# The narrow expert jobs' first layer with the token rows stationary and the weights moving

**Profile.** The page is one execution under the profiler, slowest core; times in us unless marked ns, Lnnn a source line. Parts: engine busy times, 40 slices in busy tenths (PEclk is TensorE's granted clock), DMA queues, the critical chain, the costliest instruction groups (busy, mean ns, idle before and its releaser), DMA issues.

```text
span 2709.9 us, 44426 instructions
## 1 busy us (share of the span) xinstructions
PE 2577.0 (95%) x15134; PEld 2169.7 (80%) x15135; DVE 1522.6 (56%) x2673; ACT 1145.9 (42%) x1865; POOL 313.2 (12%) x327
## 2 busy tenths in 40 slices
PE   7999989988999997999999999999999999999994
PEld 4366655557888785888888999999999999999994
DVE  5655536775222456767676888874444445445444
ACT  2244324544111334555555666663333333333333
POOL 1000000000000125111111111112112111211211
PEclk9999989999999997999999999999999999999997
DMA  5000010002111475966666888889999999999994
GB/s 147 5 6 6 16 33 16 1 1 71 50 48 43 169 145 126 313 215 217 213 214 214 253 261 253 266 253 307 349 344 337 341 347 334 345 345 335 343 346 157
DMA packets 424966, 527.44 MB, mean 195 GB/s; under 512 B 28116, under 2 KB 334808, under 8 KB 424856
## 3 DMA queue, kind: packets, MB, share of 16 engines
q1 hardware_dynamic: 403816, 464.31, 53.1%
q0 software_dynamic: 20032, 62.11, 9.8%
q10 hardware_dynamic: 1040, 0.00, 0.0%
HBM read 482.23 MB, written 44.14 MB: 194 GB/s over the span
## 4 chain that ended last, share of the span: by engine, by line
PE 58%; DMA 1%; issue 0%; DVE 0%; ACT 0%; POOLq 0%; SPq 0%; POOL 0%; DVEq 0%; ACTq 0%
PE banks L2164 21%; PE banks L2225 17%; PE banks L2176 12%; PE banks L2177 7%; PE banks L2148 1%; DMA acc_rows<-arena,rows 1%; DMA arena<-acc_rows 0%; DMA arena<-h_rows,rows 0%; DVE parts L2432 0%; DVE parts L2415 0%; SPq L2083 0%; DVE arena L2573 0%; POOLq L2109 0%; ACT arena L2404 0%; ACT parts L2306 0%
## 5 line engine op out<-in xcount | busy, mean ns | idle before, releaser
L2164 PEld LDWEIGHTS banks<-arena,arena 128*128 128x128 f32 x5376 | 603.5, 192 | 1.6
L2164 PE MATMUL banks<-arena,arena 128*128 128x128 f32 x5376 | 603.6, 275 | 0.0
L2176 PE MATMUL banks<-parts 128*128 128x512 f32 (+1 forms) x1536 | 497.8, 369 | 7.5 <-issue 7.5
L2225 PE MATMUL banks<-parts 128*128 128x512 f32 x2064 | 479.5, 391 | 0.0
L2225 PEld LDWEIGHTS banks<-parts 128*128 128x128 f32 x2064 | 384.2, 188 | 78.6
L2177 PE MATMUL banks<-parts 128*128 128x256 f32 x1536 | 430.7, 280 | 0.0
L2428 DVE TENSOR_TENSOR parts<-arena,parts 128x1024 fp32r<-128x1024 f32 x264 | 314.5, 1222 | 64.5 <-ACT parts L2299 64.5
L2176 PEld LDWEIGHTS banks<-parts 128*128 128x128 f32 x1536 | 289.1, 188 | 43.7 <-issue 7.9
L2432 DVE TENSOR_TENSOR parts<-arena,parts 128x1024 fp32r<-128x1024 f32 x192 | 233.6, 1222 | 104.2 <-ACT parts L2306 102.2
L2177 PEld LDWEIGHTS banks<-parts 128*128 128x128 f32 x1536 | 290.2, 189 | 0.4
L2461 DVE TENSOR_SCALAR arena<-banks,arena 128x128 f32<-128x128 f32 x336 | 102.0, 345 | 333.9 <-PE banks L2164 330.3
(11 more groups left out here) (336 smaller groups left out, 3392.9 us busy)
## 6 DMA issues: line engine op xcount, KB each, us to landing
arena<-in_w SPq DMA_DIRECT2D x264, 1024.0 KB, 7.8
arena<-in_w SPq DMA_DIRECT2D x66, 2048.0 KB, 12.9
arena<-in_x SPq DMA_DIRECT2D x16, 512.0 KB, 9.2
merge_raw<-in_w_in SPq DMA_DIRECT2D x32, 256.0 KB, 2.9
arena<-in_w_in SPq DMA_DIRECT2D x11, 512.0 KB, 5.7
h_rows<-arena POOLq DMA_DIRECT2D x10, 512.0 KB, 8.5
acc_rows<-arena SPq DMA_DIRECT2D x8, 512.0 KB, 5.8
arena<-acc_rows SPq DMA_DIRECT2D x8, 512.0 KB, 7.6
```

Source lines behind the costliest of these rows:

```text
L2164: last = nc.tensor.matmul(bank(g, 2 * (c % 2) + s)[:, a * JOB:a * JOB + P], w1[c][:, s, k, a * P:(a + 1) * P], xt[:, k, 0:P], start=(k == ...
L2176: nc.tensor.matmul(sums[:, :, 0:rows], first_part[p][:, 0, k, :], x_both[:, :, k, 0:rows], start=(k == 0), stop=(k == KT - 1))
L2225: last = nc.tensor.matmul(bank(g, 2 * c + h), x[:, f, h * P:(h + 1) * P], second_part(q, wide)[:, y, a, :], start=(f == 0 and x is act_hi ...
```

**Timings so far.**

| | us |
|---|---|
| median of 3 runs (2709.16 to 2715.31) | 2714.84 |
| the profiled execution's own time | 2711.94 |
| its span in the trace | 2709.9 |
| TensorE busy (95% of the span) | 2577.0 |
| VectorE busy (56%) | 1522.6 |
| ScalarE busy (42%) | 1145.9 |

**Computes.**

```python
def clamped_swiglu(hcat):
    glu, lin = hcat[..., :D_EXPERT], hcat[..., D_EXPERT:]
    glu = jnp.minimum(glu, SWIGLU_LIMIT)                  # 7.0
    lin = jnp.clip(lin, -SWIGLU_LIMIT, SWIGLU_LIMIT)
    return glu * jax.nn.sigmoid(SWIGLU_ALPHA * glu) * (lin + 1.0)

# per block of rows of one expert e
act = clamped_swiglu(xb @ w1[e] + b1[e])                  # xb: rows x 1024, w1[e]: 1024 x 2048
y = act @ w2[e] + b2[e]                                   # w2[e]: 1024 x 1024
```

**Change tried.** In a narrow job the turned token rows become stationary and the weights move, 512 columns at a time, for both halves of glu and lin. Two of the eight depths (blocks of 128 input channels) stay native; the other six are done in three fp32r products, with 12 more splits of 128 x 1024 a job beside the second layer's 8. The bias enters the sums through one more product a bank, with a 0/1 matrix that picks the expert's row of the biases. The result now has tokens on the partitions, so the activations are turned by TensorE before the second layer. The second layer goes depth by depth over both column halves. Weights are loaded by whole rows: first-layer rows of 8 KB, one depth a transfer, second-layer rows of 4 KB. All eight first-layer transfers of the next job wait until the last first-layer split of this job is done, for wide jobs too; a wide job's first split waits for all eight.

```diff
+UNSPLIT = (0, 4)
+SPLIT = tuple(k for k in range(KT) if k not in UNSPLIT)
+DEPTHS = UNSPLIT + SPLIT
...
+def load_first(g, io, eng, expert, k):
+
+    src = io.w1.rearrange("e (k p) n -> p e k n", p=P)
+    eng.dma_start(raw_weights(g)[0][:, k, :].unsqueeze(1), src[:, bass.ds(expert, 1), k, :]).then_inc(g.w1_in[k].sem, 16)
+
+
+def load_second(g, io, eng, expert, m):
+
+    src = io.w2.rearrange("e (k p) n -> p e k n", p=P)
+    eng.dma_start(raw_weights(g)[1][:, 2 * m:2 * m + 2, :].unsqueeze(1), src[:, bass.ds(expert, 1), 2 * m:2 * m + 2, :]).then_inc(g.w2_in[m].sem, 16)
...
-                    for c in range(6):
-
-                        if c < 4:
-                            sp.wait_ge(made, 8 * n + (2 * c - 6))
-                        else:
-                            sp.wait_ge(w_lo_ready, 8 * n + (4 * c - 20))
-                        load_weights(g, io, sp, expert, c)
+                    sp.wait_ge(v_lo_ready.sem, W1_PIECES * n + v_lo_ready.count)
+                    for k in DEPTHS:
+                        load_first(g, io, sp, expert, k)
+                    for m in range(FT // 2):
+                        sp.wait_ge(w_lo_ready, 8 * n + (m - 3))
+                        load_second(g, io, sp, expert, m)
...
-            def first_narrow(n, c, s):
-                for a in range(2):
-                    for k in range(KT):
-                        last = nc.tensor.matmul(bank(g, 2 * (c % 2) + s)[:, a * JOB:a * JOB + P], w1[c][:, s, k, a * P:(a + 1) * P],
-                                                xt[:, k, 0:P], start=(k == 0), stop=(k == KT - 1))
-                last.then_inc(made, 1)
...
+            def narrow_job(n):
...
+                def three(sums, high, low, part, first, final):
+                    nc.tensor.matmul(sums, high, part[:, 0], start=first, stop=False)
+                    nc.tensor.matmul(sums, low, part[:, 0], start=False, stop=False)
+                    return nc.tensor.matmul(sums, high, part[:, 1], start=False, stop=final)
+
+                def first_layer(half):
+                    for s in range(2):
+                        bank_free(n, 2 * half + s)
+                        cols = slice(s * D_EXP + half * HALF, s * D_EXP + (half + 1) * HALF)
+                        last = nc.tensor.matmul(bank(g, 2 * half + s), g.choice[:, :], g.b1_rows[:, cols], start=True, stop=False)
+                    if half:
+                        last.then_inc(slot_used.sem, 1)
+                    for a, k in enumerate(UNSPLIT):
+                        if half == 0:
+                            pe.wait_ge(g.w1_in[k].sem, 16 * n + (g.w1_in[k].count + 16))
+                        for s in range(2):
+                            nc.tensor.matmul(bank(g, 2 * half + s), x_raw[:, a, :], raw_columns(k, half)[:, s, :], start=False, stop=False)
+                    for d, k in enumerate(SPLIT):
+                        i = half * len(SPLIT) + d
+                        final = d == len(SPLIT) - 1
+                        if half == 1 and d == len(SPLIT) // 2:
+                            turn_act(0)
+                        pe.wait_ge(v_lo_ready.sem, W1_PIECES * n + (v_lo_ready.count + W1_PIECES - FIRSTS + i + 1))
+                        for s in range(2):
+                            last = three(bank(g, 2 * half + s), x_high[:, k, :], x_low[:, k, :], part_of(i)[:, :, s, :], False, final)
+                            if final:
+                                last.then_inc(made, 2)
+                        if not final:
+                            last.then_inc(slot_used.sem, 1)
...
+                first_layer(0)
+                first_layer(1)
+                for f in range(3):
+                    second_layer(f)
+                turn_act(1)
+                second_layer(3)
+                turn_rows()
+                for f in range(4, FT):
+                    second_layer(f)
...
+            def piece_high(n, i):
+                if i < len(SPLIT):
+                    landed = g.w1_in[SPLIT[i]]
+                    act.wait_ge(landed.sem, 16 * n + (landed.count + 16))
+                elif i >= FIRSTS and i % 2 == 0:
+                    landed = g.w2_in[(i - FIRSTS) // 2]
+                    act.wait_ge(landed.sem, 16 * n + (landed.count + 16))
+                if i >= 4:
+                    part_free(act, n, i - 4)
+                nc.scalar.activation(part_of(i)[:, 0], raw_of(i), ACT.Copy).then_inc(v_hi_ready.sem if i < FIRSTS else w_hi_ready, 1)
...
             def first_high(n, p):
-                if p % 4 == 0:
-                    act.wait_ge(g.w_in[p // 4], 32 * n + 32)
+                if p == 0:
+                    for k in DEPTHS:
+                        act.wait_ge(g.w1_in[k].sem, 16 * n + (g.w1_in[k].count + 16))
...
+            def piece_low(n, i):
+                if i < FIRSTS:
+                    dve.wait_ge(v_hi_ready.sem, W1_PIECES * n + (v_hi_ready.count + W1_PIECES - FIRSTS + i + 1))
+                else:
+                    dve.wait_ge(w_hi_ready, 8 * n + (i - FIRSTS + 1))
+                part = part_of(i)
+                nc.vector.tensor_tensor(part[:, 1], raw_of(i), part[:, 0], ALU.subtract).then_inc(v_lo_ready.sem if i < FIRSTS else w_lo_ready, 1)
...
+                for i in range(13, 15):
+                    piece_low(n, i)
+                limited(1)
+                piece_low(n, 15)
+                product(1)
+                for i in range(16, 18):
+                    piece_low(n, i)
+                act_low(1)
+                for i in range(18, PARTS):
+                    piece_low(n, i)
+                choose_bias(n + 1)
+                take_narrow(n + 1, False)
```

More of the change, by code:

```diff
@@ L198, in setup @@
     g.entries, g.rows = g.sb("entries", [P, (JOBS + 2) * 2 * JH]), g.sb("rows", [P, 2 * JH], I32)
-    g.w_in = [g.sem(f"w_in{s}") for s in range(RING_SLOTS)]
+    g.w1_in = [Since(g.sem(f"w1_in{k}"), 0) for k in range(KT // 2)]
     g.scattered_positions = g.sb("scattered_positions", [P, 1], I32)
@@ L253, in stage_front @@
     g.row_made, g.row_out = row_made, row_out
+    g.w1_in += [Since(w_ready[m], (16, 16, 16, 48)[m]) for m in range(KT // 2)]
+    g.w2_in = [Since(values_in, 16), Since(dv_in, 16), Since(row_moved, 16 + 16 * DIFF_HEADS), Since(gains_in, 16)]
     g.lat_sq, g.lat_out = lat_sq, lat_out
@@ L1591, in _ @@
                 sp.dma_start(dst, src).then_inc(g.bias_in, 16)
+            for k in range(4, KT):
+                load_first(g, io, sp, 0, k)
         @block.gpsimd
@@ L2290, in high, with take_wide @@
[L2290 to L2293, removed]
+            def take_wide(n):
+                for k in range(KT):
+                    if k % 2 == 0:
+                        act.wait_ge(x_turned, 4 * n + (k // 2 + 1))
+                    last = nc.scalar.activation(x_hi[:, k, :], bank(g, 4 + k // 2)[:, (k % 2) * JOB:(k % 2 + 1) * JOB], ACT.Copy,
+                                                scale=g.gain_ffn[:, k:k + 1])
+                    if k % 2 == 1:
+                        last.then_inc(xt_act, 1)
@@ new lines, in take_narrow @@
+            def take_narrow(n, after_wide):
+                for k in range(KT):
+                    if k % 2 == 0:
+                        act.wait_ge(x_turned, 4 * n + (k // 2 + 1))
+                    out = x_raw[:, UNSPLIT.index(k), :] if k in UNSPLIT else x_high[:, k, :]
+                    last = nc.scalar.activation(out, turned_row(k, after_wide), ACT.Copy, scale=g.gain_ffn[:, k:k + 1])
+                    if k % 2 == 1:
+                        last.then_inc(xt_act, 1)
+            def piece_high(n, i):
[8 more added lines that the diff above has]
+                nc.scalar.activation(part_of(i)[:, 0], raw_of(i), ACT.Copy).then_inc(v_hi_ready.sem if i < FIRSTS else w_hi_ready, 1)
@@ L2306, in first_high, with next_high, whole, wide_job @@
                 nc.scalar.activation(first_part[p][:, 0], first_of(p), ACT.Copy).then_inc(v_hi_ready.sem, 1)
-            def job(n, wide, count, next_count):
+            def next_high(n, next_count):
+                with act.If(next_count > P):
+                    for p in range(3):
+                        second_free(act, n, p + 4)
+                        first_high(n + 1, p)
+                with act.Else():
+                    act.sem_inc(v_hi_ready.sem, W1_PIECES - FIRSTS)
+                    for i in range(3):
+                        second_free(act, n, i + 4)
+                        piece_high(n + 1, i)
+            def whole(n, h, made_now, freed):
+                act.wait_ge(y_made, 4 * n + made_now)
+                nc.scalar.activation(yg[:, h, HALF:], bank(g, 2 + h), ACT.Copy, scale=weight(n, h)).then_inc(yg_act, freed)
+            def wide_job(n, count, next_count):
                 def split(i):
@@ L2312, in split @@
                     else:
[L2313 to L2317, removed]
+                        high(n, i - W1_PIECES)
                 def take_low(c, s):
@@ L2363, in whole @@
-                def whole(halves):
```

(195 more changed lines are left out.)

313 lines of the change are left out of this document (135 added, 178 removed).

**Outcome.** The edit cost 9.9% of the run time.

The changed kernel took 2981.14 us (median of 4 runs, 2973.08 to 2988.81) against 2713.57 us before: a ratio of 1.0988, 95% interval 1.0956 to 1.1021. It is 268 us slower, where 2673 us had been predicted.

What follows compares the result with a forecast made beforehand. TensorE was taken to bound the 21 narrow jobs at 40.9 us each; 2.6 us less a job, 55 us in all, minus about 13 us lost, was to turn 2713.57 us into 2673 us, range 2652 to 2712.

Steps and rivals of the forecast that it cites:

- VectorE was judged by its sum: Narrow jobs: 20 splits a job take 24.4 us on VectorE, still under 38 us with its other work.
- TensorE's sum: Narrow job's first layer on TensorE: 25.1 us plus 1.04 us for turning activations, against 28.75; 2.6 us less a job.
- 2.0 had been forecast after a loss: Narrow job on TensorE: 2.6 us less a job, of which 0.6 us was allowed as lost.
- The loss behind the second half: After a narrow job's second half, three second-layer depths (4.2 us) cover VectorE's and ScalarE's work; 0.6 us a job allowed, about 13 us.
- whole rows landing at about 420 GB/s: Next job's first-layer weights, 8.4 MB after one gate: about 420 GB/s with whole rows gives 20 us of some 25 available.
- slow loads: Narrow jobs: rows land no faster, the single gate costs about 2 us a job, giving about 2755 us; slower overall 0.13.
- 342 GB/s would fail: Next job's first-layer weights: at the mean rate of 342 GB/s, 8.4 MB would not land within some 25 us.
- hide their loads: Wide jobs: lasting about 100 us each, they should hide their weight loads.

**Why the prediction was wrong.**

The prediction was 2673 us; the changed kernel took 2981.14. The main cause is not the new first layer. It is that VectorE's job loop, longer by 27 instructions and begun at another place, came to lie so that each return of the loop and each branch into a narrow job waits about 6 us for instructions. With 60 one-element memsets put ahead of the loop, which move its instructions by 60 places and change nothing in it, the same kernel took 2683.31 us, 0.9895 of the kernel before (0.9875 to 0.9915) and 10 us from the prediction; moved by 20 places it stayed at 2958.03. The kernel before, its loop moved by 45 places, took 2845.9 us, 1.0495 of itself.

**The step that failed: VectorE was judged by its sum.** The prediction said that 20 splits a narrow job, 24.4 us, were "still under 38 us with the rest". The sum was right: a split takes 1222 ns in both kernels, and with the loop moved VectorE was busy 564 of 700 us. But the sum holds only what VectorE does and puts the way from one job to the next at nothing. In the changed kernel that way took 13.1 us between VectorE's last act for one job and its first for the next: a wait at the loop's return, 2.4 us of loading three registers, and 6.15 us at the branch to the narrow job. In the kernel before it was short, 2.9 us from the branch of the return to the narrow job's first instruction, and hidden, since a narrow job's native first layer needs VectorE only halfway through. The new first layer needs a split every 1.4 us from its fourth microsecond on, with three in stock, so the wait reached TensorE: 8.5 us a narrow job, and about 2.5 us more because TensorE was granted half its clock (0.50) for some 5.5 us behind it.

**Where the 268 us lie.** The first narrow job begins 75.6 us later than before (1902.5 against 1826.9 us), mostly because the 11 steps from one wide job to the next wait too: with the loop moved by 60 places 8.0 of the 75.6 are left. From there to TensorE's last product it is 1039.3 us, 49.5 a narrow job, where it was 848.3, 40.4 a job: 191 us more. Together that is 267 of the 268 us. With the loop moved a narrow job took 38.6 us, so the waits cost 10.9 us each: they ate the gain of the new first layer and more.

**TensorE's sum was nearly right.** The prediction had 28.75 us of first layer go to 25.1, with 1.04 us for turning the activations. Here is what TensorE's timeline showed with the loop moved by 60 places, and below it the chain of waits of the kernel before:

```profile
2297.88 0.63 PE L2276 MATMUL banks<-b_rows,choice 128*128 128x512 f32 x2
2298.34 3.60 PE L2283 MATMUL banks<-arena,x_raw 128*128 128x512 f32 x8
2309.99 0.63 PE L2276 MATMUL banks<-b_rows,choice 128*128 128x512 f32 x2
...
2327.93 0.66 PE L2300 MATMUL banks<-ident,arena 128*128 128x128 f32 x4 [1.11 <-DVE arena L2691]
...
2336.47 0.63 PE L2276 MATMUL banks<-b_rows,choice 128*128 128x512 f32 x2
```

```profile
2300.22 0.87 PE banks L2148 x8
...
2340.57 0.87 PE banks L2148 x8
```

A half of the first layer takes 12.1 us (2297.88 to 2309.99), so about 24.2 for both, 0.9 below the sum. A job takes 38.6 us (to 2336.47) against 40.35 before (2300.22 to 2340.57): 1.8 us less, where 2.0 had been forecast after a loss.

**The loss behind the second half was mis-sized.** The prediction allowed 0.6 us a job for clamp, Silu, product and a split that only three depths of second layer cover; it is 1.1 us, 23.3 us in 21 jobs.

**The DMA held, as forecast.** The prediction counted on whole rows landing at about 420 GB/s, and named slow loads as the strongest way to a slower kernel. With the loop moved, TensorE never waits in a narrow job for a split that a load had held up; from 2319 to 2337 us, in which the next job's weights land, the trace shows (slices of 0.45 us):

```profile
GB/s 410 155 121 166 164 382 419 400 400 419 382 401 455 419 437 364 437 437 419 437 419 437 437 437 437 437 419 419 437 437 364 437 419 419 437 419 419 437 401 400
```

Two of the prediction's sums on this do not come out. It said that 342 GB/s would fail, but 8.4 MB take about 24.5 us at that rate, just inside the 25 us that it gave them. And it priced slow loads at 2 us in each narrow job, 2755 us in all; in 21 jobs that is 42 us, which added to its 2673 gives 2715, and 2755 only if the whole gain is gone as well.

**Wide jobs do not quite hide their loads.** The prediction had them hidden, in wide jobs of about 100 us. In the kernel before the twelve wide jobs run from 1068.9 us, in slice 15 counted from 0 and not in slice 13, to 1826.9: 63 us each. A wide job's first split now needs all eight transfers, and with the loop moved ScalarE waits 35.2 us for them over the wide jobs; TensorE waits 9.8 us for wide splits, and the first narrow job begins 8.0 us later than before (1834.9 against 1826.9). That accounts for most of what is missing between 21 x 1.8 = 38 us of gain and the 29 that were measured.

```profile
ACT parts L2420 <- DMA arena<-in_w: 35.2, 8, 6.2
```

**What to carry to other kernels.**

An engine that runs a loop has a cost at each return and each branch that no busy sum holds: read it in the chain of waits, from the last act of one pass to the first of the next, and ask what a longer loop body does to it. When a change makes an engine stand still on "issue" at a loop's return and the instruction queue's packets grow (here 32 to 195), move the loop by a few dozen harmless instructions before judging the change, and by more than one distance: here 20 places left it 9% slower, and 60 turned it into 1% faster. And a faster schedule that needs an off-path engine earlier in a pass puts that engine's turnaround on the path, so more work left in stock across the return than the turnaround lasts should help, which no run here tried.

**What the runs showed of the hardware.**

Six programs were run: the kernel before with VectorE's loop as built and moved by 25 and 45 places, and the changed kernel with it as built and moved by 20 and 60. VectorE's return from one job to the next, to the top of this loop of about 300 instructions, took 0.2 us in three of them and 3.3 to 6.7 us in the other three, by where the loop lies. In the changed kernel as built the instruction queue brings 8 KB packets in every job (102 in 1000 us of narrow jobs); with the loop moved by 60 places it brings none from 1900 to 2600 us. As built:

```profile
q14 instruction: 102, 0.84, 0.2%
```

The price of such a wait is not fixed. With the loop of the kernel before moved by 45 places, the return behind a wide job at 1833.7 us waited 3.5 us, and two instruction packets were all that the DMA moved just then; the return at 2194.3 us, with weights landing at 283 GB/s on the mean, waited 5.9. The changed kernel's last return from a job, with no more weights to load, waited 2.7. That the weights hold up the packets fits these numbers, but no run changed the loads alone.

The Trainium skill, "Runtime: NRT & Kernel Launch", section "Instruction fetch mechanics", says that a taken branch whose target lies outside the window of two pages of instructions has to wait for that page to be fetched, and gives 16 KiB a page. The trace agrees in that the branch into a narrow job waits, for 6.15 us, while the instruction queue brings packets; these are of 8 KB. The three programs that wait (the changed kernel as built and moved by 20 places, the kernel before moved by 45) and the three that do not (the kernel before as built and moved by 25, the changed one moved by 60) can be sorted by one count, and this is an estimate. VectorE has 1282 records ahead of its loop in the trace of the kernel before and 1290 in that of the changed one, its sequencer's included; each memset adds one. With 288 and 315 instructions in the loop and blocks of 128 (8 KB at the 64 bytes an instruction has as built), one offset of 60 to 69 added to these counts makes the loops that wait touch four blocks and the others three. Blocks twice as long, with two held, would sort the six alike, so how much is held stays open. Nor does the fit hold to the instruction: with the shift of 45 the wait among the register loads comes three recorded instructions behind the top of the loop, where the fit has the edge of a block 12 to 21 behind it. The kernel before had kept clear of the waits by a few dozen instructions: moved by 25 places it took 2711.49 us, by 45 it took 2845.9.
